# Three batches of weight loads issued earlier in the queue of a two-block layer kernel

### Which function is being tuned?

```python
def hybrid_layer(x, ...):                    # first block
    proj = rms_norm(x, norm_gain) @ w_in     # 17 parts: four groups of heads, their gates
    # forgetting, block-sparse, stick-breaking and sliding-window attention, 4 heads each
    y = concatenate([o_fox * silu(fg), o_moba * silu(mg), o_sb * silu(sg), o_swa * silu(wg)])
    return x + y @ w_out

def second_block(h, ...):
    mix = nsa_gmlp_mixer(rms_norm_2(h, norm_mix_pre), w_in, ...)   # attention with compressed,
    h = h + rms_norm_2(mix, norm_mix_post)                         # selected and window branches; a gated MLP
    ffn = swiglu_ffn(rms_norm_2(h, norm_ffn_pre), w_gate_up, w_down)
    return h + rms_norm_2(ffn, norm_ffn_post)
```

### What does the change do?

Items 0 and 1 are issued ahead of out1's second raw group, with a wait for the scores and transposes that use their slots before. Items 2 to 4 are issued right behind the reload of x and the gain, ahead of the small loads. Items 5 and 6 are issued ahead of the stores of h; their wait for the gathered rows is dropped. The four small loads that stood behind items 2 to 4 stay where they were.

```diff
             def load_first_items():
-                sp.wait_ge(sc_out, nth["S", "swa", 3, 1] + 1)
+                sp.wait_ge(sc_in, nth["Z", 3, 2] + 1)
+                sp.wait_ge(tr_in, nth["qt", "swa", 3] + 1)
                 load_item(0)
                 load_item(1)
 
             def load_other_items():
+                sp.wait_ge(sc_out, nth["S", "swa", 3, 1] + 1)
                 sp.wait_ge(o_in, nth["OP", "swa", 1] + 1)
                 for i in range(2, EARLY_SLOTS - 2):
                     load_item(i)
+
+            def load_own_smalls():
                 sp.dma_start(fold[:, :], c["fold"]).then_inc(s_own_in, 16)
...
             def load_next_items():
                 sp.wait_ge(xt_lo, nth["xt", "out1", 3, 1] + 1)
-                sp.wait_ge(s_chunk, 16)
                 for i in range(EARLY_SLOTS - 2, EARLY_SLOTS):
                     load_item(i)
...
-                index["out1", 1, 0]: [load_x_again, load_gain, load_small2],
-                index["in2", 0, 0]: [load_first_items],
-                index["in2", 0, 1]: [load_other_items],
-                index["in2", 1, 0]: [lambda: store_h(0), lambda: store_h(1)],
-                index["in2", 1, 1]: [load_next_items, load_own_bias],
+                index["out1", 0, 1]: [load_first_items],
+                index["out1", 1, 0]: [load_x_again, load_gain, load_other_items, load_small2],
+                index["in2", 0, 1]: [load_own_smalls],
+                index["in2", 1, 0]: [load_next_items, lambda: store_h(0), lambda: store_h(1)],
+                index["in2", 1, 1]: [load_own_bias],
```

### Where does the old version spend its time?

How to read it: one execution, slowest core, us unless ns; L and a number is a source line. 1 busy time by engine, 2 the same in 40 slices (tenths; PEclk the granted TensorE clock), 3 DMA queues, 4 the chain that set the end, 5 groups by cost and what they waited for, 6 DMA issues and landing times.

```text
span 500.7 us, 7307 instructions; the slowest of 8 cores (493.4 to 500.7 us)
## 1 busy us (share of the span) xinstructions
PE 468.5 (94%) x2724; PEld 336.4 (67%) x2724; DVE 231.5 (46%) x521; ACT 214.0 (43%) x453; POOL 181.2 (36%) x221
## 2 busy tenths in 40 slices
PE   7989999999999999998989999999999878999965
PEld 6769767778776777766667787898578554433411
DVE  1477835453265258987544635160266672200001
ACT  3744336364354358537557623246613742111000
POOL 3778763555332333556322228455130400000000
PEclk8989999999999999999999999999999989999999
DMA  8825599322220202021020558988999999999992
GB/s 206 247 46 172 98 226 223 92 78 84 86 84 1 85 0 85 1 85 54 32 84 1 205 98 287 370 243 250 292 316 214 343 336 341 335 325 336 346 344 97
DMA packets 38095, 89.47 MB, mean 179 GB/s; under 512 B 9077, under 2 KB 19866, under 8 KB 32684
## 3 DMA queue, kind: packets, MB, share of 16 engines
q1 hardware_dynamic: 37236, 86.82, 56.9%
q10 hardware_dynamic: 600, 1.39, 1.0%
q0 software_dynamic: 224, 0.79, 0.6%
HBM read 86.58 MB, written 4.50 MB: 182 GB/s over the span
## 4 chain that ended last, share of the span: by engine, by line
PE 67%; DMA 13%; DVE 8%; ACT 4%; SPq 4%; issue 3%; POOL 0%; DVEq 0%; ACTq 0%
PE psum L1293 36%; DMA own_weights<-in_own_weights_dram 6%; PE psum L1779 6%; PE psum L1520 3%; PE psum L1476 3%; DMA RAW<-in_w_in_dram 3%; PE psum L1446 2%; PE psum L1495 2%; PE psum L1549 2%; SPq L1140 2%; DMA RAW<-in_w_out_dram 2%; DMA fox_c<-decay_scratch 2%; DMA decay_scratch<-fox_c 2%; PE psum L1588 1%; PE psum L1742 1%
## 5 line engine op out<-in xcount | busy, mean ns | idle before, releaser
L1293 PE MATMUL psum<-WR,XT 128*128 128x512 f32 (+2 forms) x1140 | 270.0, 383 | 1.5 <-POOL WR L2603 1.2
L1293 PEld LDWEIGHTS psum<-WR,XT 128*128 128x128 f32 x1140 | 198.5, 189 | 36.7 <-POOL WR L2603 3.0
L2603 POOL TENSOR_TENSOR WR<-RAW,WR 128x256 fp32r<-128x256 f32 (+2 forms) x192 | 146.9, 793 | 170.6 <-ACT WR L1843 170.5
L1843 ACT ACTIVATE WR<-RAW 128x512 fp32r<-128x512 f32 (+2 forms) x96 | 54.6, 587 | 46.2 <-DMA RAW<-in_w_in_dram 16.8
L2637 POOL TENSOR_TENSOR own_st<-own_st,st 128x1 f32<-128x1 f32 (+1 forms) x5 | 2.9, 579 | 120.8 <-DVE own_st L2214 94.1
L1959 ACT ACTIVATE prob<-prob,st 128x256 f32<-128x256 f32 (+3 forms) x48 | 25.2, 526 | 34.3 <-DVE st L2379 25.4
L1779 PE MATMUL psum<-own_weights,X 128*64 128x512 f32 (+1 forms) x192 | 38.8, 559 | 0.1
L2637 POOL TENSOR_TENSOR st<-st 128x8 f32<-128x8 f32 (+1 forms) x14 | 23.7, 1696 | 22.3 <-DVE st L2301 19.6
L1779 PEld LDWEIGHTS psum<-own_weights,X 128*64 128x64 f32 x192 | 13.4, 137 | 22.8 <-issue 22.5
L1804 PE MATMUL psum<-own_weights,actT 128*64 128x512 f32 x88 | 20.5, 599 | 5.0 <-DMA own_weights<-in_own_weights_dram 5.0
L1495 PE MATMUL psum<-ident_sb,prob 128*128 128x128 f32 x108 | 17.8, 280 | 4.1 <-ACT prob L1959 1.6
(11 more groups left out here) (290 smaller groups left out, 652.6 us busy)
## 6 DMA issues: line engine op xcount, KB each, us to landing
own_weights<-in_own_weights_dram SPq DMA_DIRECT2D x41, 1024.0 KB, 16.6
RAW<-in_w_in_dram SPq DMA_DIRECT2D x7, 1024.0 KB, 5.6
RAW<-in_w_in_dram SPq DMA_DIRECT2D x13, 512.0 KB, 5.9
own_weights<-in_own_weights_dram SPq DMA_DIRECT2D x8, 768.0 KB, 21.3
RAW<-in_w_out_dram SPq DMA_DIRECT2D x4, 1024.0 KB, 7.6
RAW<-in_w_in_dram SPq DMA_DIRECT2D x4, 768.0 KB, 13.6
x_T_raw<-in_x_T_dram SPq DMA_DIRECT2D x8, 256.0 KB, 9.4
x_and_h<-in_x_dram SPq DMA_DIRECT2D x1, 2048.0 KB, 9.9
```

Source lines behind the costliest of these rows:

```text
L1293: last = pe.matmul(outp, stationary(x), moving(y), start=start and n == 0, stop=stop and n == 2)
L1843: act.activation(WR[:, s % RING, 0, 0:w], RAW[:, g % 2, q, 0:w], ACT.Copy).then_inc(w_hi, 1)
L2603: last = pool.tensor_tensor(WR[:, s % RING, 1, lo:hi], RAW[:, g % 2, q, lo:hi], WR[:, s % RING, 0, lo:hi].bitcast(F32), ALU.subtract)
```

### What were the times without the change?

| What | Value |
|---|---|
| time, three runs | 503.94, 504.0, 519.32 us; median 504.0 |
| profiled execution | 502.49 us, span of its slowest core (1) 500.7 us |
| spans of the 8 cores | 493.4 to 500.7 us |
| PE busy | 468.5 us (94%) |
| DVE, ACT, POOL busy | 46%, 43%, 36% |
| DMA | 89.47 MB, mean 179 GB/s |
| DMA, slices from 287.9 us to 488.2 us | 243 to 370 GB/s, 8 or 9 tenths busy |
| reload of x: issue to landing | 9.9 us for 2 MB |
| raw group of w_out: issue to landing | 7.6 us (median of 4) for 1 MB |

### What was predicted before the run?

Where the change acts, TensorE was taken as the limit with one transfer beside it; in the last part, the own weights. 504.0 + 1.5 (third group's delay) - 4.5 (gain at the end) = 501.0 us, range 497.5 to 505.5.

### Did it help?

Change in run time: +1.7%.

| | Before | After |
|---|---|---|
| median of 10 runs | 503.97 us | 512.14 us |
| ratio to before | 1 | 1.0167, 95% interval 1.0125 to 1.0209 |
| profiled execution, its slowest core | 502.49 us, core 1: 500.7 us | 513.1 us, core 5: 511.3 us |
| median span of the 8 cores | 497.8 us | 505.7 us |

The kernel became 1.67% slower, 8.4 us of 503.97. In some executions the cores of one die ran at a lower clock: the ratios leave them out, and of the kernel with the position loads later, where five of six were such, one time is used and only cores 0 to 3 of the profile are read. Profiles are one of each kernel, and that of the kernel before was not taken beside the variants.

The account below looks back on a forecast made before the run.

Parts of the forecast that it names:

- they nearly fit: Between reload of x and small loads: items two to four take 9.2 us, 8.9 are free; third group 1.5 us later.
- The strongest counter-case: Ahead of out1's third raw group: 3 MB don't fit, group lands 9.2 us later, end returns 4.5; 508.7 us, within 2%.
- The gain at the end, 4.5 us: Last part: items five and six leave the saturated queue after 340 us; 4.5 us gained, of at most 5.0 idle.
- Items zero and one ahead of out1's second group: 2 MB move where DMA engines are 12% busy; they delay the second raw group, not needed before about 280 us.
- The stores of h landed in time: Stores of h still wait for the evacuation at 329 us, so they should not be later.

### Why was the prediction wrong?

The forecast was 501.0 us, a small gain; measured were 512.14 us, 1.67% slower, interval 1.25% to 2.09%.

**The main cause: 3 MB of own weights stand in the queue ahead of a raw group that TensorE has to have at once.** The kernel issues items two to four (3 MB) between the reload of x and out1's third raw group. That group then reaches ScalarE 30.8 us after the issue of the reload instead of 21.0 (medians of the cores), and TensorE waits 5.3 to 9.8 us on every core. With these three items moved alone the wait is 5.0 to 9.7 us and the kernel takes 510.6 to 511.9 us beside 500.6; with them alone put back it is gone, and the time is within 1.1% of before (ratio 1.0057). With one of the three ahead the group is 2.6 us late and the ratio 1.0097, though there five cores also wait 1.1 to 3.5 us later, ahead of the own rows' transposes, and that ratio can hold both.

**The step that failed: "they nearly fit", a delay of 1.5 us.** The prediction read mean DMA shares of 0.65 and 0.67 on one core as 8.9 us of free time in which 3 MB could go. The measured delay is 9.8 us in the median of the cores and 8.6 on that core, as though none of it were free; TensorE waits 7.8 us of it. That core was the emptiest: from the issue of the reload to the arrival of the third group its share is 0.64, and 0.66 to 0.83 on the other seven. And the mean mixes a full stretch with one where hardly a byte moves. Core 1 of the kernel before in finer steps:

```profile
core 1: us, PE busy (x) PEld busy (x) DVE busy (x) ACT busy (x) POOL busy (x), PEclk, DMA share, GB/s
283.00:288.00 5.00, 4.36 (x22) 3.37 (x21) 3.54 (x7) 2.71 (x6) 3.49 (x4) 1.00 1.00 387
288.00:292.00 4.00, 4.00 (x25) 3.44 (x24) 3.11 (x5) 1.66 (x3) 1.56 (x3) 1.00 0.46 65
292.00:295.00 3.00, 3.00 (x15) 2.50 (x14) 1.54 (x3) 1.15 (x2) 1.43 (x2) 1.00 0.32 2
```

The engines are full from 283 to 288 us, as the reload lands. The emptier time behind it is that of four small loads of position rows, which the queue engine issues between the reload and the third group. The 3 MB in front of them did not fill that time but pushed it back: the position loads took 15.3 to 19.3 us to issue instead of 7.6 to 11.0, and on core 5 of the changed kernel the stretch where hardly a byte moves lies from 303 to 309 us, at 19 and 35 GB/s. (The high rates of the later slices also begin at 300.4 us and not at 287.9; the slice between moved 98 GB/s.) In the kernel that issues the small loads first the third group, now right behind the three items, took 16.0 us to arrive on its slowest core; on the core that the prediction read it took 8.96. The Trainium skill, page "DMA: Bandwidth & Descriptors", section "Queues, rings and completion order", states that each DMA engine consumes a queue's descriptors in ring order; these 16.0 us agree.

**What looked like the cause, and is not.** In the trace after, the queue engine spends 19 us on core 5 in the issue of the four small position loads, and the third group goes out 23.8 us after the reload instead of 14.3 (medians of the cores). With the small loads issued first the group goes out almost as early as before, 15.0 us after the reload, and TensorE still waits 4.6 to 9.5 us (ratio 1.0169). With the position loads taken away from there, 4.6 to 5.8 us of wait stay on the four cores that were read. So the bytes ahead are the main part. What the position loads add behind them is not settled: 1.5 us of the group's arrival on those four cores, and one time of 504.93 us beside 500.56, which is 0.9% over the kernel before and not 1.67%.

**A term that was left out: the clock.** After the wait the granted clock on core 5 is 0.50, the lower of two levels (1.2 GHz), for three microseconds, and on each core the next 60 matmuls take 15.8 to 16.4 us instead of 13.9: 1.9 to 2.5 us more. The Trainium skill, "TensorE: Matmul & The Clock Gate", section "What's actually happening", says that the throttled state is the default and that activity releases it; the trace agrees: 0.72 over the ten microseconds with the wait, 0.50 from 314 to 317 us as the matmuls resume, and 1.00 from 319 on.

**The strongest counter-case had the mechanism.** The sentence on the other side, that the 3 MB don't fit and the group lands 9.2 us later, is what happened, 9.8 us in the median. It was priced at 508.7 us, without the lower clock, and lay outside the range that was given.

**The gain at the end, 4.5 us: right in the profile, wrong as a gain of the early loads.** From the first gate-up matmul to the end the cores take 66.7 us instead of 70.9, so 4.2 came back. In the median of the cores the down product's wait for items fell from 4.3 to 0.9 us. But the end also shortens to 67.5 us where items two to four alone are moved and TensorE arrives late; that a late TensorE finds more of its items landed fits this and was not tested by itself. With items two to four put back TensorE comes to that point only 1.1 us later and the end is 66.3 us, so the lateness is not needed for a short end. Yet that kernel is no faster (ratio 1.0057), and items zero and one moved alone, without any wait for a raw group, gave a ratio of 0.9988 (0.9961 to 1.0015), no gain that can be measured. The kernel before has one profile, with a median span of 497.8 us where its runs beside the variants have 494.8 and 494.3. How much of the 4.2 us belongs to the early loads is not settled.

**What held.** Items zero and one ahead of out1's second group delayed nothing. The stores of h landed in time in the changed kernel: no core waits there. That second point is frail: with items two to four put back, and so in the queue shortly ahead of items five and six, four of eight cores waited 2.2 to 4.0 us ahead of the transposes of the rows gathered from the stored h, which fits a ratio above one; with only item two ahead, and three and four in that place, five cores waited 1.1 to 3.5 us.

**The sum after the fact**, from one profile each: from the reload of x to the first gate-up matmul 162.6 - 151.2 = 11.4 us more, of which the wait is 7.8 (median of the cores), the lower clock 2.3, and 1.3 not located; the end gives back 4.2. That leaves 7.2 us, beside 7.9 between the median spans and 8.4 by the ratio.

### What carries over to other kernels?

When a prefetch is moved up a queue, find the next transfer behind it that an engine needs at once, and charge the prefetch's full bytes at the queue's rate to that transfer (here some 3 us for each MB), whatever the mean DMA share says; read that share on every core and in fine steps. A wait of 5 to 10 us on TensorE also cost some 2 us of slower clock behind it. What an early load is worth has to be tried alone: items zero and one gave nothing measurable, though the down product waited 5.0 us for items on the slowest core.

### What did the hardware show beside?

The queue engine itself can be held in an issue. Two loads of 1024 words of 4 bytes each took 15.93 us to issue on core 5 behind loads of 5.5 MB; on the same core of the kernel before, behind 2.5 MB, they took 5.73 (first line):

```profile
277.65 5.73 SPq L1140 DMA_DIRECT2D st<-in_cmp_pos_k_dram  x2
...
285.66 15.93 SPq L1140 DMA_DIRECT2D st<-in_cmp_pos_k_dram  x2
```

A DMA engine's busy share is also no measure of the bytes it moves. When the large loads had landed, core 5 of the changed kernel had only the tiny ones left until its third group was issued at 306.80 (same columns as above):

```profile
303.00:306.00 3.00, 1.43 (x7) 0.85 (x5) 2.91 (x6) 0.00 (x0) 0.00 (x0) 1.00 0.46 19
306.00:309.00 3.00, 0.00 (x0) 0.00 (x0) 1.74 (x3) 0.00 (x0) 0.00 (x0) 0.89 0.59 35
```

The engines were 0.46 and 0.59 busy with 19 and 35 GB/s, and the group then arrived in 5.24 us.
